# Last stage begun with the other half, PE's small matmuls placed later, and a reordered last row block

**Trace summary.** How to read it: one execution, slowest core, us unless ns; L and a number is a source line. 1 busy time by engine, 2 the same in 40 slices (tenths; PEclk the granted TensorE clock), 3 DMA queues, 4 the chain that set the end, 5 groups by cost and what they waited for, 6 DMA issues and landing times.

```text
span 3179.9 us, 49061 instructions; the slowest of 8 cores (3164.2 to 3179.9 us)
## 1 busy us (share of the span) xinstructions
PE 3054.3 (96%) x17100; PEld 1522.1 (48%) x17100; DVE 1550.0 (49%) x2431; ACT 1066.2 (34%) x1904; POOL 677.6 (21%) x604
## 2 busy tenths in 40 slices
PE   5888899999989999999999999999999999999998
PEld 2445566666555444444444444444444444444443
DVE  6777555555553115766665222156666640002454
ACT  4676666666674222122222011022222211112111
POOL 4512200000001330122222111122222221211333
PEclk9999999999999999999999999999999999999999
DMA  7321211110333787545454788745454457777652
GB/s 208 97 56 38 43 22 35 22 35 7 74 116 100 193 202 189 103 86 92 81 93 79 172 170 178 154 97 93 82 92 85 88 105 141 149 154 157 206 162 100
DMA packets 86367, 346.23 MB, mean 109 GB/s; under 512 B 9104, under 2 KB 17552, under 8 KB 70128
## 3 DMA queue, kind: packets, MB, share of 16 engines
q0 software_dynamic: 28768, 177.68, 32.7%
q1 hardware_dynamic: 57360, 165.42, 15.8%
HBM read 455.72 MB, written 64.49 MB: 164 GB/s over the span
## 4 chain that ended last, share of the span: by engine, by line
PE 87%; DVE 5%; issue 3%; DMA 2%; ACT 2%; SPq 1%; DVEq 0%; POOL 0%; ACTq 0%; POOLq 0%
PE psall L790 31%; PE psall L832 18%; PE psall L603 7%; PE psall L738 7%; PE psall L852 6%; PE psall L688 4%; PE psall L669 3%; PE psall L623 3%; PE psall L770 3%; DMA arena<-xT 1%; DVE arena L1094 1%; PE psall L870 1%; DMA arena<-w_down 1%; DVE arena L1141 1%; PE psall L612 1%
## 5 line engine op out<-in xcount | busy, mean ns | idle before, releaser
L790 PE MATMUL psall<-arena 128*128 128x512 bf16 x4592 | 993.1, 379 | 4.5 <-DVE arena L1244 4.5
L790 PEld LDWEIGHTS psall<-arena 128*128 128x128 bf16 x4592 | 449.6, 98 | 547.8 <-issue 7.5
L832 PE MATMUL psall<-arena 128*128 128x512 bf16 x2816 | 610.0, 380 | 3.9 <-DMA arena<-w_down 3.9
L603 PE MATMUL psall<-arena 128*128 128x512 bf16 x1600 | 482.7, 383 | 10.2 <-DVE arena L1094 8.6
L832 PEld LDWEIGHTS psall<-arena 128*128 128x128 bf16 x2816 | 275.9, 98 | 337.6 <-issue 6.5
L987 ACT ACTIVATE arena<-psall 128x512 f32<-128x512 f32 x246 | 146.9, 597 | 669.6 <-PE psall L790 666.0
L942 ACT ACTIVATE arena<-psall 128x512 bf16<-128x512 f32 (+3 forms) x640 | 320.4, 534 | 133.7 <-PE psall L673 64.3
L1333 DVE TENSOR_TENSOR arena<-psall,arena 128x512 f32<-128x512 f32 x64 | 41.3, 686 | 519.6 <-PE psall L832 519.6
L852 PE MATMUL psall<-arena 128*128 128x512 bf16 x1024 | 228.7, 382 | 3.9 <-DMA arena<-vbuf 3.9
L688 PE MATMUL psall<-arena 128*128 128x129 bf16 x2176 | 226.9, 221 | 1.9 <-DVE arena L1166 0.6
L669 PE MATMUL psall<-arena 128*128 128x512 bf16 (+3 forms) x640 | 223.2, 350 | 4.0 <-ACT arena L942 2.2
(11 more groups left out here) (164 smaller groups left out, 3246.1 us busy)
## 6 DMA issues: line engine op xcount, KB each, us to landing
arena<-hbuf SPq DMA_DIRECT2D x96, 512.0 KB, 9.2
arena<-w_gate POOLq DMA_DIRECT2D x44, 1024.0 KB, 8.1
arena<-w_up POOLq DMA_DIRECT2D x44, 1024.0 KB, 8.1
arena<-w_down POOLq DMA_DIRECT2D x64, 704.0 KB, 8.3
hbuf<-arena SPq DMA_DIRECT2D x64, 512.0 KB, 8.1
arena<-w_in POOLq DMA_DIRECT2D x17, 1024.0 KB, 8.5
arena<-xT SPq DMA_DIRECT2D x16, 1024.0 KB, 9.3
arena<-xT SPq DMA_DIRECT2D x32, 512.0 KB, 6.3
```

The source lines that it names most:

```text
L603: mm = pe.matmul(ps[b], lhsT=wB[wi % 3][:, k, c0:c0 + 128], rhs=uT[:, k, tc * 512:tc * 512 + 512], start=k == 0, stop=k == 15)
L790: mm = pe.matmul(ps[bank], lhsT=weights[:, k0 + k, c0:c0 + 128], rhs=u[:, k, :], start=first and k == 0, stop=done and k == 7, skip_group_ ...
L832: mm = pe.matmul(ps[bb[t]], lhsT=wd[q % 3][:, f % 22, :], rhs=aT[:, f, t * 512:t * 512 + 512], start=f == 0, stop=f == NF - 1)
```

**Starting point.**

- device time, median (lowest) of the runs: 3186.61 us (3183.88 us)
- the profiled execution: its time: 3181.45 us
- its span, slowest core (core 6): 3179.9 us
- spans of the eight cores: 3164.2 to 3179.9 us
- granted TensorE clock, mean of the cores: 0.992 to 0.994
- PE (TensorE matmul) busy: 3054.3 us, 96% of the span
- DVE (VectorE), ACT (ScalarE), POOL (GpSimd) busy: 1550.0, 1066.2, 677.6 us
- share of PE in the chain that ended last: 87%

**Reference program.**

```python
u = rms_norm(h, g_attn)
qa, ka, va, qd, kd, vd = split(u @ w_in)
ya = swa_sink_attention(rms_norm(qa), rms_norm(ka), va, sinks, slopes)   # window 128, "local"
yd = rms_norm(diff_attention(rms_norm(qd), rms_norm(kd), vd, lam), g_sub) * (1 - lam_init)
h = h + concatenate([ya, yd]) @ w_out
u2 = rms_norm(h, g_ffn)
h = h + (silu(u2 @ w_gate) * (u2 @ w_up)) @ w_down                       # w_down: 5632 x 2048
gate = sigmoid(rms_norm(h, g_ple) @ w_ple_gate)                          # the last stage
return h + gate * rms_norm(p @ w_ple_proj, g_ple_out)
```

**Patch.** The last stage takes hf 0 first, then hf 1. The v of both halves goes through `vbuf`; that of hf 0 is loaded during the down product of hf 1, that of hf 1 after it. The sums and root mean squares of the last norm are split: those of hf 0 stand in the down product of hf 1, those of hf 1 behind the first unit of the last stage. Weight blocks 2 and 3 of the last stage are loaded two units later. In the planner, the local transposes stand 3000 instead of 1100 planned ns behind their block, the sums of squares of the later chunks 3400 instead of 2800 ns behind their split, and the gram products (of w_ple_proj) get a further 4500 ns of other work ahead of them. The first weight sums of the second feed-forward half (which prepare its gate and up blocks) stand before the last addition of the first half's down product instead of behind it. The last unit does its p product first, then its gate columns one half after the other, and its last addition moves from GpSimd to VectorE.

```diff
         me = {}
-        wait_ss = 4300 if wi < 8 else 2800
+        wait_ss = 4300 if wi < 8 else 3400
 
...
                 if par == 1:
-                    self.later(1100, lambda: tpose(n))
+                    self.later(3000, lambda: tpose(n))
 
...
     def gram(self):
-        out = [(4000, lambda: None)]
+        out = [(4000, lambda: None), (4500, lambda: None)]
         for m in range(2):
...
     accbuf = nc.dram_tensor("accbuf", [128, HT], F32, kind="Internal").ap()
-    vbuf = nc.dram_tensor("vbuf", [D, HT], BF16, kind="Internal").ap()
+    vbuf = nc.dram_tensor("vbuf", [D, S], BF16, kind="Internal").ap()
     xv = xT.rearrange("(kc p) s -> p kc s", p=128)
...
 
-        uG = at(0, [128, 16, HT], BF16)
-        u0p = at(100, [128, 16, HT], BF16)
+        uP = [at(o, [128, 16, HT], BF16) for o in (0, 100)]
         wpp = at(40, [128, 2, D], BF16)
...
 
-        order = [(nb * 4 + n2, hf) for nb in range(4) for hf in (1, 0) for n2 in range(4)]
+        order = [(nb * 4 + n2, hf) for nb in range(4) for hf in (0, 1) for n2 in range(4)]
 
...
 
+            def v_sums(hf, b0):
+                for t in range(2):
+                    settle(b0 + t)
+                    pe.matmul(ps[b0 + t], lhsT=ones_f[:], rhs=r2[hf][:, t * 512:t * 512 + 512], start=True,
+                              stop=True).then_inc(s_rm, 1)
+                    free[b0 + t] = (s_rl, 2 * hf + t + 9)
+
             for hf in range(2):
...
                     bb = ((0, 1), (2, 3), (4, 5), (6, 7))[n % 4]
+                    if hf == 1 and n == 8:
+                        w.wait_ge(d_acc, 32)
+                        v_sums(0, 4)
                     settle(bb[0])
...
             for i, (n, hf) in enumerate(order):
-                u = uG if hf == 1 else u0p
+                u = uP[hf]
                 gb, eb = ((0, 1), (2, 3)) if i % 2 == 0 else ((4, 5), (6, 7))
...
                 w.wait_ge(d_wp[wi % 4], 16 * (wi // 4 + 1))
-                settle(gb[0])
-                settle(gb[1])
-                for k in range(16):
-                    if hf == 1:
-                        w.wait_ge(s_v, 16 + k + 1)
-                    else:
-                        w.wait_ge(d_v, 64)
+                w.wait_ge(d_v, 64 * (hf + 1))
+                w.wait_ge(d_pp, 32)
+
+                def gate(k, t):
+                    mm = pe.matmul(ps[gb[t]], lhsT=wp[wi % 4][:, k, (n % 2) * 128:(n % 2) * 128 + 128],
+                                   rhs=u[:, k, t * 512:t * 512 + 512], start=k == 0, stop=k == 15)
+                    if k == 15:
+                        mm.then_inc(s_pg, 1)
+                        free[gb[t]] = (s_sgs, 2 * i + t + 1)
+
+                def proj():
+                    settle(eb[0])
+                    settle(eb[1])
                     for t in range(2):
-                        mm = pe.matmul(ps[gb[t]], lhsT=wp[wi % 4][:, k, (n % 2) * 128:(n % 2) * 128 + 128],
-                                       rhs=u[:, k, t * 512:t * 512 + 512], start=k == 0, stop=k == 15)
-                        if k == 15:
-                            mm.then_inc(s_pg, 1)
-                            free[gb[t]] = (s_sgs, 2 * i + t + 1)
+                        for kc in range(2):
+                            mm = pe.matmul(ps[eb[t]], lhsT=wpp[:, kc, n * 128:n * 128 + 128],
+                                           rhs=pTb[:, kc, hf * HT + t * 512:hf * HT + t * 512 + 512], start=kc == 0, stop=kc == 1)
+                        mm.then_inc(s_pp, 1)
+                        free[eb[t]] = (s_tt, 2 * i + t + 1)
+
+                if i < 31:
+                    settle(gb[0])
+                    settle(gb[1])
+                    for k in range(16):
+                        for t in range(2):
+                            gate(k, t)
+                    proj()
+                else:
+                    proj()
+                    for t in range(2):
+                        settle(gb[t])
+                        for k in range(16):
+                            gate(k, t)
                 if i == 0:
                     w.wait_ge(s_eaccv, 2)
-                    w.wait_ge(d_acc, 32)
-                    for j in range(4):
-                        settle(4 + j)
-                        pe.matmul(ps[4 + j], lhsT=ones_f[:], rhs=r2[j // 2][:, j % 2 * 512:j % 2 * 512 + 512], start=True,
-                                  stop=True).then_inc(s_rm, 1)
-                        free[4 + j] = (s_rl, j + 9)
-                    w.wait_ge(d_pp, 32)
-                settle(eb[0])
-                settle(eb[1])
-                for t in range(2):
-                    for kc in range(2):
-                        mm = pe.matmul(ps[eb[t]], lhsT=wpp[:, kc, n * 128:n * 128 + 128],
-                                       rhs=pTb[:, kc, hf * HT + t * 512:hf * HT + t * 512 + 512], start=kc == 0, stop=kc == 1)
-                    mm.then_inc(s_pp, 1)
-                    free[eb[t]] = (s_tt, 2 * i + t + 1)
+                    v_sums(1, 6)
 
...
 
+            def v_rstd(hf, b0):
+                for t in range(2):
+                    r = r2[hf][:, t * 512:t * 512 + 512]
+                    w.wait_ge(s_rm, 2 * hf + t + 9)
+                    act.activation(out=r, in_=ps[b0 + t], func=AF.Ln, scale=1.0 / D, bias=EPS).then_inc(s_rl, 1)
+                    w.wait_ge(s_rl, 2 * hf + t + 9)
+                    act.activation(out=r, in_=r, func=AF.Exp, scale=-0.5).then_inc(s_rs, 1)
+
             for hf in range(2):
...
                     gc = cst[:, C_GPLE + n:C_GPLE + n + 1]
+                    if hf == 1 and n == 8:
+                        v_rstd(0, 4)
                     w.wait_ge(s_h1, 2 * di + 2)
-                    if hf == 0:
-                        w.wait_ge(d_us[n % 2], 16 * (n // 2))
-                        act.activation(out=us[n % 2], in_=h1[n % 3], func=AF.Copy, scale=gc).then_inc(s_v, 1)
-                    else:
-                        act.activation(out=uG[:, n, :], in_=h1[n % 3], func=AF.Copy, scale=gc).then_inc(s_v, 1)
+                    w.wait_ge(d_us[n % 2], 16 * (hf * 8 + n // 2))
+                    act.activation(out=us[n % 2], in_=h1[n % 3], func=AF.Copy, scale=gc).then_inc(s_v, 1)
                     if n == 0:
...
                         act.activation(out=sqE, in_=h1[n % 3], func=AF.Square).then_inc(s_esq, 1)
-            for j in range(4):
-                r = r2[j // 2][:, j % 2 * 512:j % 2 * 512 + 512]
-                w.wait_ge(s_rm, j + 9)
-                act.activation(out=r, in_=ps[4 + j], func=AF.Ln, scale=1.0 / D, bias=EPS).then_inc(s_rl, 1)
-                w.wait_ge(s_rl, j + 9)
-                act.activation(out=r, in_=r, func=AF.Exp, scale=-0.5).then_inc(s_rs, 1)
             for v in range(64):
+                if v == 2:
+                    v_rstd(1, 6)
                 w.wait_ge(s_sgs, v + 1)
...
                     bb = ((0, 1), (2, 3), (4, 5), (6, 7))[n % 4]
+                    if hf == 0 and n == 15:
+                        weight_sums(1, 0)
                     w.wait_ge(d_h1[n % 3], 16 * (hf * H1C[n % 3] + n // 3 + 1))
...
                         norm_u(1, KN[n])
-                    if hf == 0 and n == 15:
-                        weight_sums(1, 0)
                     if n == 15:
...
                 gb, eb = ((0, 1), (2, 3)) if i % 2 == 0 else ((4, 5), (6, 7))
-                for t in range(2):
+                def gated(t):
                     v = 2 * i + t
-                    c0 = hf * HT + t * 512
                     w.wait_ge(s_pg, v + 1)
...
                     dve.tensor_tensor(out=sg[v % 4], in0=ps[gb[t]], in1=r2[hf][:, t * 512:t * 512 + 512], op=ALU.mult).then_inc(s_sgs, 1)
+
+                def p_term(t):
+                    v = 2 * i + t
+                    c0 = hf * HT + t * 512
                     w.wait_ge(s_pp, v + 1)
...
                                              in1=r3[:, c0:c0 + 512], op0=ALU.mult, op1=ALU.mult).then_inc(s_tt, 1)
+
+                def times(t):
+                    v = 2 * i + t
                     w.wait_ge(s_sig, v + 1)
...
                     dve.tensor_tensor(out=tt[v % 4], in0=tt[v % 4], in1=sg[v % 4], op=ALU.mult).then_inc(s_tm, 1)
+
+                if i < 31:
+                    for t in range(2):
+                        gated(t)
+                        p_term(t)
+                        times(t)
+                else:
+                    p_term(0)
+                    p_term(1)
+                    gated(0)
+                    times(0)
+                    gated(1)
+                    times(1)
+                    w.wait_ge(s_tm, 64)
+                    w.wait_ge(d_h3[1], 16 * 7)
+                    w.wait_ge(d_o3[3], 16 * 7)
+                    dve.tensor_tensor(out=o3[3][:, 512:HT], in0=tt[3], in1=h3[1][:, 512:HT], op=ALU.add).then_inc(s_tm, 1)
 
...
             for i, (n, hf) in enumerate(order):
-                if i % 8 == 0:
+                if i % 8 == (2 if i < 8 else 0):
                     for q in range(2):
```

(25 more changed lines are left out.)

**Estimate beforehand.** TensorE, busy for 96% of the span, was taken to bound the kernel nearly everywhere; gains of 12 + 3 + 4.5 + 2 + 4 + 2 = 27.5 us, taken as 25 for overlap, gave 3161 us, between 3147 and 3178.

**After the run.** Run time went down by 0.58%.

The changed kernel takes 3167.05 us (median), against 3186.61 us before: a ratio of 0.9942, 95% interval [0.9927, 0.9958], or 18.5 us (13 to 23). The prediction was 3161 us, between 3147 and 3178. The profiled execution took 3166.56 us with a span of 3165.0 us (core 4); the spans of the eight cores are now 3159.1 to 3165.0 us, where they were 3164.2 to 3179.9 us.

The account below looks back on a forecast made before the run.

Parts of the forecast that it names:

- The wait for v: Last stage: of 6.5 us from a 3.9 us wait for v and a slow unit behind it, 4 us won.
- only slightly late: Load of half 1's v begins some 8 us later, against one p-and-gate schedule of about the same length.
- The end: From last gate matmul to last addition, 5.96 us, shrinks by 2 us with p product first and halves in turn.
- The weight sums: Start of second feed-forward half: TensorE's 4.5 us wait vanishes, and with it probably a slow restart, 2 us.
- the things that could go the other way: Late v load, held-up down-product weights, lower clock at each gap, transposes holding score banks: 3195 us; slower by over 2% 0.02.
- The local transposes: Local attention: the transposes' 14.3 us wait for VectorE's normalization should lose some 12 us.
- The sums of squares: They wait 12.2 us in all; only the later chunks move, by 0.6 us, put at a 3 us gain.

**Why the prediction was right in sum and uneven in its terms.**

**The main cause.** The largest single part of the 18.5 us, 8.3 us (5 to 12) when made alone, is that two weight blocks of the last stage are loaded two units later. In the kernel before they ran beside the load of v (the last stage's input, of the half that comes second), which so reached TensorE too late on half of the cores; those cores are the slowest, and the time is that of the slowest core. With this one step put back in the changed kernel, four cores wait 5.4 to 6.4 us for v again and the ratio to before is 0.9980 [0.9969, 0.9991] instead of 0.9942; this step alone, in the kernel before, removes the wait on all cores and gives 0.9974 [0.9962, 0.9985], 8.3 us. The swap of the halves, the largest edit, does not remove the wait; what the swap is worth alone no run shows.

**The wait for v, predicted as 4 of 6.5 us.** The prediction had v's load begin later than before and arrive "only slightly late", so that part of the wait would stay. The first half of this is so: on the slowest cores the load began 7.5 us behind the down product's end instead of 1.8. The step that failed is the lateness: v had landed 24.6 us behind the down product's end instead of 38.4, and 8 us before TensorE's first matmul that needs it. So the whole of wait and slow restart is won: the gate stretch of the slowest core was 257.6 us, that of cores without the wait 251.0, which makes 6.5 us. (The stretch fell to 250.1 us, because 1.7 us of sums moved out of it into the down product and 0.9 us of p product moved in.) The reason given, two weight loads out of the way, was right: v's four loads landed in 28.1 us (median) beside the weights and in 11.0 us after the change. The Trainium skill, page "DMA: Bandwidth & Descriptors", section "Queues, rings and completion order", says that a DMA engine takes turns between the queues it has work for, packet by packet. The trace agrees on the turns: in 18 us of the kernel before, while the weights loaded, the profile counts 278 packets of their queue (2.00 MB) and 284 of the queue with the loads of v (1.01 MB), nearly one for one; how many of them one turn holds no run here shows.

**The end, predicted as 2 us, is 5.1 us** (13.48 to 8.36 us from the last gate matmul to the end of the span; 4.3 without the p product that only changed sides). The prediction counted the way from the last gate matmul to the last addition, and nothing behind it; that is the step that failed. (The row that it read as the last addition belongs to GpSimd's closing drain; the addition ends at the same 3172.58.) In the traces the span ends 7.3 us behind GpSimd's last operation, because GpSimd closes with a drain of 8.4 us from about that operation's start and the other engines end with it. So taking the last addition off GpSimd counts beyond the addition's own time: with it given back to GpSimd and the p product still first, the end takes 11.51 us, so 3.15 us are the engine's and 1.97 us the order's. The order's share is the 2 us that were predicted, but 0.86 of it is the p product, which now stands ahead of the gate matmuls.

**The weight sums, predicted as 6.5 us, are worth 5.8 us** by themselves (one run): with them put back, the stretch from the down product on grows by 4.8 us and the next one by 1.0 us. The change as a whole shows less there, about 1.5 + 0.9 us on the mean core, partly since TensorE waits 4.8 us instead of 3.3 for the down product's weights. The prediction named that loss among the things that could go the other way, but put nothing for it into the sum. In one run the wait went back to 3.4 us with the v of a half stored contiguously instead of in rows of 2 KB at a pitch of 4 KB.

**The local transposes, predicted as 12 us, gave 5.8 us** (207.5 to 201.7 us, every core). Their wait for the normalization, 14.3 us, did go. But the scores, sums of squares and transposes now wait 13.8 us for VectorE's addition of the score bias, which released 1.2 us of waiting before; that TensorE now reaches the next score before VectorE has done its older work is our reading of these waits. The step that failed is that the prediction counted a wait as won without asking which engine would be behind it. No run undid this part alone. Nothing else of the change is known to act in this stretch: with the place of the sums of squares put back it stayed at 201.7 to 201.8 us.

**The sums of squares, predicted to gain 3 us, lost 3.8 us.** This is the wrong sign. Put back from 3400 to 2800 planned ns, the stretch of the heads falls from 616.9 to 613.1 us. The longest wait (4.5 us, in the last head) vanishes with 3400 and that head gets 3.3 us shorter; but in each of the seven heads before, small waits get more: the sums wait 12 times instead of 7, and the scores for ScalarE and VectorE 16 times instead of 2. These waits grow from 6.7 to 14.8 us, and the seven heads take 7.1 us longer. The step that failed took a total of waits, one of them long, as something that moving all the sums would shorten.

**The sum.** 25 us were forecast. The terms on the slowest cores add up to 14.9 us in the profiled executions, with 1.3 us lost in the start that the change does not touch, and the runs give 18.5 us. That the time fell inside the range is in part luck: the transposes and the sums of squares brought 13 us less than forecast, the wait for v and the end 5.6 us more, and the range was 31 us wide.

**What to carry to other kernels.**

A wait on a load that is late by a few us is best met by asking what else is in the DMA queues at that time: moving two loads that nobody needs for a while took the wait away (8.3 us), and reordering the stage without moving them did not. In a kernel on several cores, look at every core's trace: a wait that only half of them have still sets the time. Waits that a planner's delay removes must be counted by stretch, not by line, since the wait moves to the next engine. Moving only the one step that waits long, and not all of its kind, is what the seven heads suggest; it was not tried. And ask which engine ends last behind the last operation: here 3.15 us came from taking the last addition off GpSimd.

**What the hardware showed that was not expected.**

The span ended 7.3 us behind the last operation of GpSimd in three kernels (3172.58 to 3179.9, 3157.66 to 3165.0, 3160.97 to 3168.3), whether the last addition and the last store came from its result or 2.7 us behind it from VectorE's. In each, GpSimd's closing drain took 8.4 us (8395 to 8400 ns), from about the start of its last operation until 0.2 us before the end. The Trainium skill, page "Runtime: NRT & Kernel Launch", section "The ~15µs preamble/postamble breakdown", gives about 1.5 us for the wait for all engines after a kernel, and 1.5 and 2 us for the resets behind it. The trace has some 7.1 of the 7.3 us in GpSimd's drain, which that list does not name; whether the listed stages come behind the span no run here shows.

With the weight loads ahead of it, a 256 KB store of v took 15.3 to 19.8 us to land, on all eight cores until 0.2 us behind the last of the weight blocks; with two of the three blocks moved away it took 3.5 to 6.1 us. The load of v that waited for the store was held up by that much.

After a wait of 5.1 us in the down product (kernel after, core 4) the granted clock was 0.50, the lower of TensorE's two levels, 1.2 GHz, from 2037 to 2042 us, and 0.98 in the 5 us behind. The units behind the waits for v of 3.9 us (kernel before) and 6.3 us (the two weight loads put back) took 9.49 and 9.25 us instead of 6.91, at a granted clock of 0.50 to 0.52 in their first 4.5 us: a wait of that length cost 2.3 to 2.6 us more than itself.
